# A decoder block on eight cores: token blocks between the first projections, convolution units between gate units, decay sums fetched two scan steps ahead

### What does this kernel compute?

```python
xn = rms_norm(h, norm_w)                       # x * rsqrt(mean(x*x) + eps) * w, D = 2048
proj = xn @ w_in                               # q, k, v, z_attn, z_ssd, xbc, dt, gate logits
q, k, v, z_attn, z_ssd, xbc, dt_raw, gate_logits = split(proj)
q = partial_rope(q, positions); k = partial_rope(k, positions)
attn = dilated_mixture_attention(q, k, v)      # 3 groups (window, dilation), merged by their denominators
y_attn = (attn * silu(z_attn)) @ w_attn_br
xbc = silu(causal_depthwise_conv(xbc))         # 4 taps, channels of x, B and C
y = chunked_scan(xbc, softplus(dt_raw))        # 8 groups of heads, chunks of 128 tokens, states carried on
y_ssd = rms_norm(y * silu(z_ssd)) @ w_ssd_br
gates = sigmoid(gate_logits + gate_b)
h = h + (gates[0] * y_attn + gates[1] * y_ssd) @ w_out
out = rms_norm(h, final_norm_w)
```

### What was edited?

Four things change. (1) The token blocks become items of `ATT` (xq square and mean, xr root, reciprocal and scaling, xt transposes, xe eviction), and `first_step` places them between the first units; the two za units each of head blocks 0 and 1 move from steps 1 and 4 to the front. The core's own tokens come first (`XORD`), through four input buffers. The norm weights, now broadcast over partitions by a transfer, are multiplied in at the scaling, and ScalarE evicts the transposes. The rotary tables are computed first, 128 x 256 instead of 64 x 2048, stored to DRAM and loaded back in their final layout. The second and third weight load wait until the blocks 5 and 7 have landed. (2) The 16 units of a scan group stand in another order. (3) The rows of decay sums of step q+2 are issued at f1 of step q. (4) GpSimd issues a weight load at the unit behind the last use of the buffer's old tile.

```diff
@@ weight_tiles
+            if first:
+                w_in(("za", 0), (ZAOFF, 256))
+                w_in(("za", 1), (ZAOFF + 256, 256))
...
+XORD = list(range(8, 16)) + list(range(8))
+def first_step():
+    def x(kinds, n):
+        return [("x" + k, n) for k in kinds]
...
+    units = [za[0], za[1], za[2], za[3], q[0], q[1], k[1], k[3]] + klo + v
+    out = x("qrt", 0) + x("qrt", 1) + x("qe", 2)[:1] + x("e", 0) + x("rt", 2) + x("q", 3) + x("e", 1) + x("rt", 3) + x("e", 2) + x("e", 3)
+    out += x("qr", 4) + [za[0]] + x("t", 4) + x("qrt", 5) + x("q", 6) + x("e", 4) + x("rt", 6) + x("q", 7) + x("e", 5) + x("rt", 7) + x("e", 6) + x("e", 7)
+    out += [za[1]]
+    prev = []
+    for u, ns in ((za[2], (8,)), (za[3], (9,)), (q[0], (10,)), (q[1], (11,)), (k[1], (12, 13)), (k[3], (14, 15))):
+        for n in ns:
+            out += x("q", n)
+            if prev:
+                out += x("e", prev.pop(0))
+            out += x("r", n)
...
+        out.append(u)
+        for n in ns:
+            out += x("t", n)
...
@@ ssd_plan
-            units = [("conv", g, 4, 0), ("conv", g, 4, 1)] + [("conv", g, i, h) for i in range(4) for h in range(2)]
-            units += [("conv", g, 5, 1), ("gate", 8 + g)] + [("z", g, wt, q) for q in range(2) for wt in range(2)]
+            x = [("conv", g, i, h) for i in range(4) for h in range(2)]
+            z = [("z", g, wt, q) for q in range(2) for wt in range(2)]
+            units = [("conv", g, 4, 0), ("conv", g, 4, 1), ("conv", g, 5, 1), x[0], x[1], ("gate", 8 + g), x[2], x[3], x[4], x[5], z[0], x[6], z[1], x[7], z[2], z[3]]
@@ sp_program
             csb_dma(0, 0)
+            csb_dma(0, 1)
         elif it[0] == "f1":
             _, g, c = it
-            nx = g * 8 + c + 1
+            nx = g * 8 + c + 2
@@ dve_program
+            V.scalar_tensor_tensor(out=m.xsb[n % 3], in0=m.xin[n % 4], scalar=rs, in1=m.nw_b, op0=ALU.mult, op1=ALU.mult).then_inc(*ev.sig("x_scaled", "x scaled", n))
@@ pool_program
-        if it in FIRST:
-            w_dma(FIRST[it] + 2)
+        if it[0] in ("conv", "gate", "z"):
+            if free is not None:
+                w_dma(free + 3)
+            free = used.get(("halo mm", it[1]) if it[0] == "conv" and it[2] == 5 else ("proj",) + it)
```

More of the change, by code:

```diff
@@ L367, in ssd_plan @@
             if g < 8:
-                if 2 <= s <= 11:
+                if s >= 2 and units[s - 2][0] == "conv" and units[s - 2][2] != 5:
                     out.append(("tr",) + units[s - 2][1:])
-                if s in (5, 7, 9, 11):
-                    out.append(("hist", g, (s - 5) // 2))
+                if s >= 3 and units[s - 3] in x[::2]:
+                    out.append(("hist", g, units[s - 3][2]))
                 if g == 0 and s in (1, 2):
@@ L382, in ssd_plan @@
                 out.append(("f1", g, 0))
-            if g < 8 and 1 <= s <= 11:
+            if g < 8 and s >= 1 and units[s - 1][0] == "conv":
                 out.append(("silu",) + units[s - 1][1:])
@@ L1201, in dve_program @@
-    nwT = cst[:, C_NWT:C_NWT + KC]
-    for tb in range(NB):
-        ssc, rs = m.stat[:, tb:tb + 1], m.stat[:, 16 + tb:17 + tb]
-        V.wait_ge(*ev.at("x squared", tb))
-        V.tensor_scalar(out=rs, in0=ssc, scalar1=1.0 / D, scalar2=EPS, op0=ALU.mult, op1=ALU.add).then_inc(*ev.sig("x_mean", "x mean", tb))
-        V.wait_ge(*ev.at("x root", tb))
-        V.reciprocal(out=rs, in_=rs).then_inc(*ev.sig("x_rs", "x rs", tb))
-        V.wait_ge(*ev.at("x rs", tb))
-        V.tensor_scalar(out=m.xsb[tb % 2], in0=m.xin[tb % 2], scalar1=rs, scalar2=None, op0=ALU.mult).then_inc(*ev.sig("x_scaled", "x scaled", tb))
-        V.wait_ge(*ev.at("xT", tb))
-        V.tensor_tensor(out=m.xnT[:, :, tb * 128:(tb + 1) * 128], in0=bank(4 + 2 * (tb % 2), 2).bitcast(BF16).rearrange("p (k t) -> p k t", k=KC),
-                        in1=nwT.unsqueeze(2).to_broadcast([128, KC, 128]), op=ALU.mult).then_inc(*ev.sig("x_normed", "xnT", tb))
-        table_step(tb)
@@ L1214, in dve_program, with turned @@
-    V.wait_ge(*ev.at("table", "sin"))
-    V.tensor_scalar(out=m.Stab[0:64, :], in0=m.Stab[0:64, :], scalar1=cst[0:64, C_SIGN:C_SIGN + 1], scalar2=None, op0=ALU.mult).then_inc(*ev.sig("sine_signed", "sine"))
-    V.wait_ge(*ev.at("sine"))
-    V.wait_ge(*ev.at("table", "cos"))
-    V.wait_ge(*ev.at("msk"))
+    V.memset(m.Ctab[0:64, :], 1.0)
+    V.memset(m.Stab[0:64, :], 0.0).then_inc(*ev.sig("tables_set", "tables set"))
+    ti = m.ti.bitcast(I32)
+    def turned(ins, n):
+        ins.then_inc(*ev.sig("angles", "ang", n))
+        V.wait_ge(*ev.at("ang", n))
@@ new lines, in dve_program @@
+    turned(V.tensor_scalar(out=m.turns[:, 0:2, :], in0=m.tf, scalar1=0.0, scalar2=None, op0=ALU.is_lt), 6)
+    turned(V.tensor_tensor(out=m.tf, in0=m.tf, in1=m.turns[:, 0:2, :], op=ALU.add), 7)
+    V.scalar_tensor_tensor(out=m.tf, in0=m.tf, scalar=1.0, in1=m.tf, op0=ALU.is_ge, op1=ALU.subtract).then_inc(*ev.sig("angles", "angle"))
+    V.wait_ge(*ev.at("sin"))
+    V.tensor_scalar(out=m.turns[:, 1, :], in0=m.turns[:, 2, :], scalar1=-1.0, scalar2=None, op0=ALU.mult).then_inc(*ev.sig("tables_turned", "turned tables"))
@@ L1221, in dve_program @@
+    V.wait_ge(*ev.at("nw"))
     for it in ATT:
         kind = it[0]
-        if kind == "rope":
+        if kind == "xq":
+            n = it[1]
+            V.wait_ge(*ev.at("x squared", n))
+            V.tensor_scalar(out=m.stat[:, 16 + n:17 + n], in0=m.stat[:, n:n + 1], scalar1=1.0 / D, scalar2=EPS, op0=ALU.mult, op1=ALU.add).then_inc(*ev.sig("x_mean", "x mean", n))
+        elif kind == "xr":
+            n = it[1]
+            rs = m.stat[:, 16 + n:17 + n]
+            V.wait_ge(*ev.at("x root", n))
+            V.reciprocal(out=rs, in_=rs).then_inc(*ev.sig("x_rs", "x rs", n))
+            V.wait_ge(*ev.at("x rs", n))
+            V.scalar_tensor_tensor(out=m.xsb[n % 3], in0=m.xin[n % 4], scalar=rs, in1=m.nw_b, op0=ALU.mult, op1=ALU.mult).then_inc(*ev.sig("x_scaled", "x scaled", n))
+        elif kind == "rope":
@@ L1228, in dve_program @@
             n = QKS.index(("qk",) + key)
+            if n == 0:
+                V.wait_ge(*ev.at("tables"))
+                V.wait_ge(*ev.at("Tbd"))
             if n:
```

178 lines of the change are left out of this document (102 added, 76 removed).

### What did one profiled run look like?

How to read it: one execution, slowest core, us unless ns; L and a number is a source line. 1 busy time by engine, 2 the same in 40 slices (tenths; PEclk the granted TensorE clock), 3 DMA queues, 4 the chain that set the end, 5 groups by cost and what they waited for, 6 DMA issues and landing times.

```text
span 2862.6 us, 45957 instructions; the slowest of 8 cores (2828.6 to 2862.6 us)
## 1 busy us (share of the span) xinstructions
PE 2499.0 (87%) x16226; PEld 1469.5 (51%) x16226; DVE 1635.8 (57%) x2208; ACT 1257.0 (44%) x2515; POOL 325.1 (11%) x317
## 2 busy tenths in 40 slices
PE   1299988988988998999899888989898969999998
PEld 1266665664655564464546464645454534444443
DVE  4646557558466654539596867777786825211133
ACT  2213433333333345448576767666675735200012
POOL 0000000000000001001111111111111112233310
PEclk9999999999999999999999999999999989999999
DMA  6312432343341348242535243434343479867674
GB/s 178 122 30 54 84 64 49 73 70 63 68 81 45 65 65 136 35 84 54 100 60 90 59 87 73 80 73 78 82 78 74 86 160 138 162 119 133 119 164 144
DMA packets 206207, 255.87 MB, mean 89 GB/s; under 512 B 120544, under 2 KB 164064, under 8 KB 191456
## 3 DMA queue, kind: packets, MB, share of 16 engines
q0 software_dynamic: 131472, 130.30, 31.7%
q1 hardware_dynamic: 74512, 122.64, 14.2%
HBM read 348.19 MB, written 35.00 MB: 134 GB/s over the span
## 4 chain that ended last, share of the span: by engine, by line
PE 57%; DVE 19%; DMA 10%; issue 10%; ACT 3%; DVEq 1%; SPq 1%; POOL 0%; ACTq 0%; POOLq 0%
PE ps L618 20%; PE ps L653 10%; PE ps L667 9%; PE ps L781 8%; DVE arena L1377 6%; PE ps L902 3%; DMA arena<-CSd 3%; PE ps L678 2%; DMA Gd<-arena 1%; DMA xnT<-w_o 1%; DMA Std<-arena 1%; DVE arena L1351 1%; DMA arena<-Std 1%; DVE arena L1244 1%; PE ps L634 1%
## 5 line engine op out<-in xcount | busy, mean ns | idle before, releaser
L618 PE MATMUL ps<-xnT,wbf 128*128 128x512 bf16 x4352 | 993.0, 388 | 12.1 <-DVE arena L1328 9.2
L618 PEld LDWEIGHTS ps<-xnT,wbf 128*128 128x128 bf16 x4352 | 428.3, 100 | 532.5 <-issue 64.1
L653 PE MATMUL ps<-xnT,wbf 128*128 128x512 bf16 (+1 forms) x2048 | 440.0, 374 | 27.8 <-DVE arena L1244 24.8
L1377 DVE SCALAR_TENSOR_TENSOR arena<-arena,cst_s 128x1024 f32<-128x1024 f32 x264 | 344.2, 1304 | 38.0 <-ACT arena L1057 19.3
L653 PEld LDWEIGHTS ps<-xnT,wbf 128*128 128x128 bf16 x2048 | 193.7, 99 | 252.8 <-issue 41.7
L667 PE MATMUL ps<-wbf,xnT 128*128 128x256 bf16 x2368 | 277.7, 280 | 22.5 <-DVE arena L1244 22.4
L667 PEld LDWEIGHTS ps<-wbf,xnT 128*128 128x128 bf16 x2368 | 256.7, 124 | 38.0 <-issue 24.0
L1501 POOL DMA_DIRECT2D wbf<-wt x145 | 111.9, 772 | 1429.6 <-PE ps L653 646.7
L781 PE MATMUL ps<-wbf,xnT 128*128 128x256 bf16 x2048 | 229.8, 274 | 0.1
L781 PEld LDWEIGHTS ps<-wbf,xnT 128*128 128x128 bf16 x2048 | 199.7, 98 | 25.9 <-issue 1.8
L1258 DVE TENSOR_TENSOR arena<-ps,arena 128x512 f32<-128x512 f32 (+1 forms) x96 | 65.9, 687 | 257.4 <-PE ps L710 257.2
(11 more groups left out here) (163 smaller groups left out, 3076.1 us busy)
## 6 DMA issues: line engine op xcount, KB each, us to landing
wbf<-wt POOLq DMA_DIRECT2D x88, 1024.0 KB, 8.9
arena<-CSd SPq DMA_DIRECT2D x64, 512.0 KB, 4.6
wbf<-wt POOLq DMA_DIRECT2D x56, 512.0 KB, 7.5
arena<-x SPq DMA_DIRECT2D x24, 1024.0 KB, 5.9
Od<-arena SPq DMA_DIRECT2D x64, 128.0 KB, 2.4
arena<-Od SPq DMA_DIRECT2D x32, 256.0 KB, 2.8
Gd<-arena SPq DMA_DIRECT2D x32, 256.0 KB, 4.6
arena<-Gd SPq DMA_DIRECT2D x32, 256.0 KB, 7.7
```

The source lines that it names most:

```text
L618: ins = PE.matmul(out=bank(b0 + tt), lhsT=wb[:, kc, ct * 128:(ct + 1) * 128], rhs=rhs(koff + kc, tt), start=(first and kc == 0), stop=(las ...
L653: ins = PE.matmul(out=bank(b0 + j + n)[:, 0:t1 - t0], lhsT=wb[:, kc, ct * 128:(ct + 1) * 128], rhs=m.xnT[:, kc, t0:t1], start=(kc == 0), s ...
L1377: V.scalar_tensor_tensor(out=m.cacc[k % 2], in0=m.xraw[h][:, t:t + 1024], scalar=cst[:, C_CW + cti * 4 + t:C_CW + cti * 4 + t + 1], in1=m. ...
```

### What were the times without the change?

| | |
|---|---|
| median of 3 runs | 2864.47 us (2864.35 to 2875.57) |
| the profiled execution's own time | 2863.66 us |
| its span, slowest core (core 5) | 2862.6 us |
| spans of the other cores | 2828.6 to 2853.2 us |
| PE busy | 2499.0 us, 87% |
| DVE busy | 1635.8 us, 57% |
| ACT busy | 1257.0 us, 44% |
| POOL busy | 325.1 us, 11% |

### What happened to the run time?

The edit saved 4.7% of the run time.

The changed kernel takes 2737.49 us, the median of four runs (2728.24 to 2739.93); the kernel before took 2869.35 beside it (2864.35 to 2875.57). The ratio is 0.9534, with a 95% interval of 0.9500 to 0.9567: 132 us less. The prediction was 2732, with 2690 to 2785 as its range.

The account below looks back on a forecast made before the run. TensorE, busiest nearly everywhere, was taken to bound the kernel through its standstills and the slower clock behind them. Savings of 54 (opening), 68 (scan groups) and 10 (last turn), 132 us off 2863.7, gave 2732, 80% range 2690 to 2785.

Parts of the forecast that it names:

- The opening, 54: Up to the end of the first step: units fitted between the token blocks save 54 us, bounds 38 to 62.
- The 10.6 for each of the six alternating units: First step: each of six units alternating with transposes takes 10.6 us, set by ScalarE's work and VectorE's scaling.
- Rival (b): Opening: TensorE's slow clock holds throughout, the units cost 50 us more, total 2782; chance 0.10.
- the two us kept back for steps one and four: Attention steps one and four may wait a little without their moved za units, so 54 was taken instead of 56.8.
- The scan groups, 68: Scan groups: earlier fetch, load rule and interleaving cut waits and slow clock from 21.1 to 10.5 a group, 68 us.
- rival (a): Double buffers absorb VectorE's lag: 30 us more won in the scan groups, 6 in the opening, total 2696; chance 0.20.
- The last turn, 10: Last sixteen gate units: waits of 8.40 and 14.71 go, one of 14 returns at the fifth unit; 10 us won.
- A new wait for weights: Listed sign that the prediction is wrong: TensorE waiting for weights where it had not before; no size given.
- (c): Scan groups: the wait moves to steps 3 to 5 and the turn, 38 us more, total 2770; chance 0.14.
- (d): Opening: ScalarE is slower by 1 to 1.5 us a block, total 2752; counted inside the likeliest range.
- (e): Turn of a scan group: one serial chain makes the kernel slower than before, needing 21 us more a turn; chance 0.02.
- (f): The change does nothing, which would need the first units to wait for all blocks; chance 0.02.

### Why the prediction came out as it did

**The opening, 54.** The steps lie close: the first block is scaled by 37.2 (34 forecast), the first unit starts at 52.1 (50), the second ends at 91.5 (89.7), block 15 is transposed at 156.4 (153), the step ends at 198.3 (196). The first block's 3.2 come from the constants, which VectorE has at 18.9 (17 forecast), and from the two clearings, 1.76 each where nothing was to take over 0.7. The 10.6 for each of the six alternating units holds in the mean alone, 10.8: they start 8.7 to 13.3 apart. On the count of the prediction the stage wins 252.8 - 198.3 = 54.5. Missed was the clock: I counted 4.0 and nothing behind the second unit. The run with the extra products puts it at 5.5 to 7.1 or more, and za and q units of 8.0 and 8.2 show it behind later gaps too. Rival (b) had it at 50 more; its direction was right and its size far off. The Trainium skill, "TensorE: Matmul & The Clock Gate", section "Part 1: The HAM clock gate", has the clock follow how busy the engine has been; with extra products and nothing else added, the first unit went from 9.13 to 7.15, so the trace agrees. Opening and attention as a whole show 48.8 instead of 54.5, because the attention steps behind the first step took 803.8 in this execution; before it was 798 without the moved units. Eleven profiles with the new opening or a variant of it show 790.9 to 805.2 there, so the two us kept back for steps one and four cannot be read at this size. The four profiles taken on one chip, two with the old opening (1043.5, 1045.0) and two with the new (988.2, 991.8), stand 54 apart in the mean. The step came out as forecast to within some 5 us.

**The scan groups, 68.** In the six groups between step 9 and step 57, a group went from 148.7 to 136.5, 12.2 less where 10.6 was the sum; 6.4 groups make 78. By parts, in us a group over the same six: the fetch 7.7 measured alone and 8.5 put back (6.8 of wait less 1.1 at the turn and 2.0 of clock make 7.7 forecast), the load rule 1.7 (1.7 forecast), the order 2.6 (1.2 left in the forecast). So the term that was mis-sized is the interleaving: I had followed VectorE's lag and left 8.0 of waits and 2.5 of clock, and 7.0 and, by the busy time that is gone, about 1.4 stayed. Counted in the trace, the eight scan steps hold 2, 2, 2, 2, 2, 1, 0, 0 sets of taps before and 2, 2, 1, 2, 2, 1, 1, 0 after, as the prediction had it: one set moves from the third step to the seventh, and one step of the first half is lighter for it, not two. The 10 more go a third of the way to rival (a).

**The last turn, 10: this step failed.** From the first gate unit of the ninth group to the last diagonal product the cores took 136.0 before and 132.9 after: 3 won. The step said that the gate store behind the loads of finished rows comes back as a wait of 14 at the fifth unit. That wait is there, and was shown when nothing stood before it, but at 20.30, and with it the stretch took 137.0: in that run, with the weights in time, the step won nothing. And TensorE first meets the fourth unit's weights, which I had followed through the groups and not here: GpSimd issues them behind its skip product (L1592, an elementwise product of the scan step), 5.6 after the buffer came free (2199.55 to 2205.18), and beside 7 MB of other loads. The new load rule is not what brings this wait: with the fetch alone, on the kernel before, it stands at the same unit (TensorE's waits there, 2255 to 2400):

```profile
PE ps L619 <- DMA wbf<-wt: 13.5, 1, 13.5
```

"A new wait for weights" was named as a sign of being wrong, and it showed. In the total the two misses, 10 more in the groups and 7 less here, nearly cancel; that the sum met the 132 measured to the microsecond is luck.

**The rivals.** (c) fell: no wait at the turn of a group is above 1.4, and none inside one above 2.5. (d) fell: ScalarE took 3.7 a block between 66 and 78, where 4.6 was forecast; the first block, 3.2 late, and the clock cover the 2 us by which the first step is late. (e) and (f) fell.

### What carries over to other kernels?

A transfer that is fetched one step earlier costs two lines of code and was worth more than a new order of all units; look for the store that an engine's queue waits for ahead of a load. Where two waits stand beside each other behind one cause, taking one away shows the other: take away the cause, here 7 MB in one go that could be cut up. And where one part of a program spreads by more than the effect sought, compare the stage and not the total.

### What did the runs show of the hardware that I had not expected?

The attention steps, with the same code, differ between cores and executions by as much as several edits here are worth: from the end of the first step to the first gate unit 803.8 us (mean of the cores) in the changed kernel's profile, 793.9 in the run of the opening alone and 790.9 in the one with the order put back. It is not the chip alone: two runs of the last turn on one chip show 793.9 and 803.1. In the changed kernel's profile, VectorE's waits for the statistics read back from DRAM, from 300 to 1100, were on core 6:

```profile
DVE arena L1342 <- DMA arena<-Std: 41.3, 4, 13.3
```

and on core 0:

```profile
DVE arena L1342 <- DMA arena<-Std: 9.0, 2, 6.7
```

What makes this transfer slow on one core and not on another stays open.

A weight load of 512 KB on GpSimd's queue took 9.3 by itself, 25.7 beside the 7 MB on SP's queue, and in the median 15.7 in the run with pieces of 1 MB and 8.7 in the run with pieces of 512 KB. The Trainium skill, "DMA: Bandwidth & Descriptors", section "Queues, rings and completion order", says that each DMA engine takes turns between the queues that it has work for; the rows agree in that the load is slower beside the other queue's. The smaller pieces were also spread over twice as many units, so whether their size or the amount in flight decides by how much is not shown.

Sixteen transposes took 1.86 or 1.87 us in each of the first four blocks and behind the gap of 8.20, and 1.06 right behind a unit. The first four stand at 37 to 50, where the view shows a granted clock of 1.00; in the run with the extra products the last two of these four took 1.05. So the slow level must be read from durations there.
